# A hybrid decoder layer on 8 cores: the gates' product and POOL's merge take other places in their engines' order

**Trace summary.** The page is one execution under the profiler, slowest core; times in us unless marked ns, Lnnn a source line. Parts: engine busy times, 40 slices in busy tenths (PEclk is TensorE's granted clock), DMA queues, the critical chain, the costliest instruction groups (busy, mean ns, idle before and its releaser), DMA issues.

```text
span 661.9 us, 14342 instructions; the slowest of 8 cores (652.1 to 661.9 us)
## 1 busy us (share of the span) xinstructions
PE 553.7 (84%) x4375; PEld 396.8 (60%) x4375; DVE 446.0 (67%) x997; ACT 352.3 (53%) x838; POOL 171.4 (26%) x268
## 2 busy tenths in 40 slices
PE   1547994988799796998899988999798989998994
PEld 1336542776557673775666776678567756664661
DVE  5157465878767785688767896689668856754423
ACT  3466547545656466554755666646665556433221
POOL 7011101522402231022401441054204310231222
PEclk9869886798889896997979997999799989999998
DMA  7999999201113102130114111311221201011301
GB/s 122 191 166 159 165 155 180 72 28 42 51 34 137 42 31 80 46 117 24 48 34 160 33 34 64 131 51 30 80 84 31 80 2 48 18 53 33 128 1 67
DMA packets 30506, 50.50 MB, mean 76 GB/s; under 512 B 5946, under 2 KB 17821, under 8 KB 30432
## 3 DMA queue, kind: packets, MB, share of 16 engines
q1 hardware_dynamic: 14768, 35.38, 16.7%
q0 software_dynamic: 15664, 14.21, 16.5%
HBM read 50.63 MB, written 13.26 MB: 97 GB/s over the span
## 4 chain that ended last, share of the span: by engine, by line
PE 57%; issue 14%; DVE 13%; ACT 8%; POOL 3%; SPq 2%; DMA 2%; DVEq 1%; ACTq 0%; another core or an unknown queue 0%; POOLq 0%
PE pb L456 53%; DVE yx L1111 2%; DVE caccs L1119 2%; DVE og L1119 2%; ACT caccs L794 2%; DMA xb<-xp 2%; DVE yx L1116 1%; PE pt L479 1%; POOL mrgT L1557 1%; DVE tg L1119 1%; DVE ebn L1119 1%; DVE smp L1119 1%; DVE ATm L1111 1%; ACT ecums L794 1%; PE pt L607 1%
## 5 line engine op out<-in xcount | busy, mean ns | idle before, releaser
L456 PE MATMUL pb<-xnT,w_in_bf 128*128 128x256 bf16 (+1 forms) x1728 | 217.8, 280 | 21.7 <-DMA w_in_bf<-w_in 9.6
L456 PEld LDWEIGHTS pb<-xnT,w_in_bf 128*128 128x128 bf16 (+1 forms) x1728 | 170.6, 100 | 58.5 <-issue 28.3
L456 PE MATMUL pb<-w_in_bf,xnT 128*128 128x512 bf16 (+1 forms) x512 | 98.9, 335 | 12.5 <-ACT tg L794 7.6
L1119 DVE SCALAR_TENSOR_TENSOR caccs<-xbc_raw,prm,caccs 128x256 f32<-128x256 f32 x144 | 62.3, 488 | 36.4 <-ACT caccs L794 36.2
L1557 POOL TENSOR_TENSOR mrgT<-tg 128x256 bf16<-128x256 f32 x64 | 50.9, 795 | 137.9 <-DVE tg L1119 132.2
L456 PEld LDWEIGHTS pb<-w_in_bf,xnT 128*128 128x128 bf16 x512 | 40.8, 100 | 52.8 <-issue 19.9
L794 ACT ACTIVATE tg<-pb 128x512 f32<-128x512 f32 x64 | 38.1, 595 | 57.1 <-PE pb L456 46.1
L456 PE MATMUL pb<-wout,mrgT 128*128 128x512 bf16 x256 | 66.6, 421 | 2.2 <-POOL mrgT L1557 2.2
L1119 DVE SCALAR_TENSOR_TENSOR tg<-tg,pb 128x512 f32<-128x512 f32 x64 | 43.8, 684 | 31.9 <-PE pb L456 28.4
L456 PE MATMUL pb<-ogT,wbrg 128*128 128x256 bf16 x256 | 39.6, 279 | 13.4 <-DVE tg L1119 13.4
L456 PEld LDWEIGHTS pb<-wout,mrgT 128*128 128x128 bf16 x256 | 26.5, 106 | 38.7 <-issue 17.1
(11 more groups left out here) (226 smaller groups left out, 1004.4 us busy)
## 6 DMA issues: line engine op xcount, KB each, us to landing
xb<-xp SPq DMA_DIRECT2D x32, 512.0 KB, 4.3
yp<-xb SPq DMA_DIRECT2D x16, 512.0 KB, 2.8
w_in_bf<-w_in POOLq DMA_DIRECT2D x7, 1024.0 KB, 55.9
wout<-w_out POOLq DMA_DIRECT2D x2, 1024.0 KB, 66.7
w_in_bf<-w_in POOLq DMA_DIRECT2D x2, 768.0 KB, 19.6
ebn<-sgla SPq DMA_DIRECT2D x5, 256.0 KB
glas<-ebn SPq DMA_DIRECT2D x5, 256.0 KB
ebn<-sssm SPq DMA_DIRECT2D x5, 256.0 KB
```

The lines of the kernel that those rows point to most:

```text
L456: return e.matmul(out, lhsT=lhsT, rhs=rhs, start=start, stop=stop)
L1119: return e.scalar_tensor_tensor(out=out, in0=in0, scalar=scalar, in1=in1, op0=op0, op1=op1)
```

**Starting point.**

- time, median of 3 runs: 660.16 us (659.68 to 660.18)
- the profiled execution: its own time: 663.43 us
- its span, slowest of 8 cores: 661.9 us (the others 652.1 to 659.1)
- TensorE matmul busy (PE): 553.7 us, 84%
- VectorE busy (DVE): 446.0 us, 67%
- ScalarE busy (ACT): 352.3 us, 53%
- GpSimd busy (POOL): 171.4 us, 26%
- chain that ended last: PE, issue, DVE, ACT, POOL: 57%, 14%, 13%, 8%, 3%
- waits in total: POOL mrgT for DVE tg: 132.2 us, 49 times
- waits in total: ACT sqj for DVE yx: 27.0 us, 14 times
- waits in total: PE pb for DVE tg: 20.1 us, 11 times
- waits in total: ACT tg for POOL mrgT: 10.1 us, 8 times

**Computes.**

```python
hn = rmsnorm(x, norm_g)
q, k, v, g, a_lr, z, xbc, dt_raw, gate_a, gate_b = split(hn @ w_in)
o, S_new = gla_recurrence(qh, kh, vh, log_a, S0)
o = rmsnorm(o, gla_norm_g) * silu(g)
y, h_new = ssd_recurrence(xs_h, dt, A, Bh, Ch, h0)
y = rmsnorm((y + d_skip * xs_h) * silu(z), ssd_norm_g)
merged = sigmoid(gate_a) * (o @ w_br_gla) + sigmoid(gate_b) * (y @ w_br_ssd)
out = x + merged @ w_out          # then a final rmsnorm
```

**Change tried.** In steps 2 and 6 of the periods that hold both kinds of work, VectorE makes the gates' product right after `og`, ahead of the y chain, instead of behind it. POOL makes its merge ahead of the roots of the SSD norm (steps 2 and 6). The lines of the input norm's roots move in the text along with it, but in step 7 they stand ahead of the merge as before, so POOL's order there is unchanged.

```diff
@@ VectorE, y_phase, i % 4 == 2
                                 ins = stt(og[:, hs], b[:, hs], sm[:, 8 + h:9 + h], gt[:, hs], ALU.mult, ALU.mult)
                             ins.then_inc(*ogd.up(c))
+                            if 1 <= p:
+                                gate_mul(p, i)
                             e.wait_ge(*ymm.at(c))
...
-                    if 1 <= p <= NSC:
+                    if 1 <= p <= NSC and (i % 4 != 2 or p == NSC):
                         gate_mul(p, i)
@@ POOL, y_phase
+                    if i == 7 and p + 2 < NSC:
+                        input_rstd(2 * p + 5)
+                    if 1 <= p <= NSC:
+                        merge(p, i)
                     if p < NSC and i % 4 == 2:
                         e.wait_ge(*ysq.at(c))
...
-                    if i == 7 and p + 2 < NSC:
-                        input_rstd(2 * p + 5)
-                    if 1 <= p <= NSC:
-                        merge(p, i)
```

**Predicted.** The prediction took TensorE as the seldom idle engine of the gate phase. Over seven periods, 7 x 0.75 us gained in step 2 less 7 x 0.55 us lost in step 6 left 1.4 us: 659.0 us, range 655.5 to 663.0.

**After the run.** Change in run time: +2.2%.

The kernel with the change takes 675.42 us (674.68 to 676.71), against 660.17 us before: slower by the ratio 1.0221, 95% interval 1.0182 to 1.026, or 15.3 us. Spans are 669.3 to 675.2 us, and every core lost 13 to 19 us. In one execution of the kernel before (691.17 us) and one of the experiment with the filled wait (702.17 us) the cores of one die ran slower at a lower granted clock; ratios leave these out, and so does the time given for that experiment.

The account below looks back on a forecast made before the run.

Parts of the forecast that it names:

- The forecast loss of step 6: Step 6: the product delays the y chain, the tanh of step 7 and the following phase; 7 x 0.55 us lost.
- The forecast gain of step 2: Step 2: TensorE no longer waits 0.82 us for the product's bank; 7 x 0.75 us gained.
- The forecast's way to the slower side: Steps 2 and 6: SSD norm 0.65 us later, step 2 gains only 0.2 us; 662.6 us; slower by over 0.2%: 0.26.
- Every row of the forecast: Timeline rows for steps 2 and 6 before the change, from which the 0.82 us and 0.64 us waits were read.
- POOL's part: Step 2: the merge, queued behind the SSD norm's roots, releases the next tanh after 0.85 us of idle ScalarE; change removes this.

Follow-up runs that it names:

- the experiment with the filled wait: Whole change plus 8 overwritten 512-column matmuls in the odd chunk's wait for ATm, periods 1 to 3; 671.6 us, ratio 1.018 against the kernel before.

**Why the prediction was wrong.**

**The main cause.** In step 6 the y chain (SSD output, skip, gate) is on the path that sets the end: its squares on ScalarE stand ahead of the tanh of step 7, and that ahead of the next period. The change puts the gates' product in front of it. With the change in step 6 alone the kernel took 669.71 us against 660.63, 9.1 of the 15.3 us. With nothing of the change but 0.59 us of spare VectorE work in front of the y chain of step 6 it took 666.5 against 659.19 us, and the stretch from og of step 6 to the next period grew by 0.60 us in five of six periods.

**The forecast loss of step 6, 7 x 0.55 us = 3.9 us: right mechanism, too small.** In periods 1 to 6 the squares of the y chain came 0.82, 0.82, 1.62, 0.96, 1.31 and 1.62 us later (medians of the eight cores). The product is 0.59 us of it, and that is all the forecast had. Two terms were missing. The product also needs the tanh of step 6, which on ScalarE stands behind the convolution's SiLUs: VectorE waited 0.71 us for it in period 3, with the y chain ready. And the state multiplication of the y chain now runs beside POOL's merge and takes 0.64 instead of 0.41 us. Against this, POOL's earlier merge gave back 0.25 us in five periods and 1.3 us in period 6, which the forecast left out too. So the stretch from og to the next period grew by 0.57, 0.56, 1.37, 0.70, 1.06 and 0.31 us, 4.6 us in all. Period 7 was counted like the others, but there the product waits 1.25 us for branch matmuls, og's transposes then wait 4.31 instead of 2.93 us, TensorE runs at a granted clock of 0.50 for 4 us behind them, and from og to the end 3.9 us are lost. The mean granted clock of that stretch fell from 0.97 to 0.91; how much of the loss is the clock, no run tests.

**The forecast gain of step 2, 7 x 0.75 us = 5.3 us: this step failed.** The forecast took TensorE's wait for the product, 0.82 us in period 4, as time won, with the branch matmuls done by the time the product starts. The wait did shrink: TensorE's waits for the product fell from 20.1 to 4.9 us. But what TensorE needs next came little earlier. In periods 4 to 6 TensorE now waits 0.94 to 1.04 us for the tanh, which stands behind the y chain's squares on ScalarE, and the time from og to the masked scores of the odd chunk shortened by only 0.15 to 0.36 us, of which POOL's merge alone gives 0.27. The product's old place was free on VectorE, which waits there for the roots of the SSD norm: it stood idle 1.05 us in front of `yg` in these periods, and 1.64 us with the product gone from it.

In periods 1 to 3, which carry the decode samples' GLA work, VectorE began these scores 14.9, 14.8 and 15.4 us behind og before and 15.0 to 15.1 us after, so TensorE waits 2.2 us for them instead, and at a worse place. In two of these periods the low clock behind the old wait, 3.2 to 3.3 us, cost 0.1 to 0.2 us on most cores; now it falls on matmuls that nothing covers, which takes 7.57 in place of 5.89 us in 20 of 24 stretches. That this is the clock is shown twice: with that wait filled by matmuls whose result is thrown away all 24 went back to 5.89 us, and in the four others of the change itself the wait was as long and the clock stayed high. In period 7 the branch matmuls were not done: the product waited 2.91 us for them, with the y chain behind it, and the scores came 1.2 us later. With the change in step 2 alone the kernel took 665.28 us against 660.63, a loss of 4.65 us.

**The forecast's way to the slower side**, 662.6 us, was that the SSD norm comes late and makes VectorE late for the next chunk. The normed result did come 0.82 us later in step 3, but VectorE made the next masked scores within 0.4 us of before in periods 1 to 6. So lateness was not the price: in periods 1 to 3 the price was the clock, which the forecast left out, and it counted on a gain shrinking to 0.2 us and not on a loss.

**The rows.** Every row of the forecast came from period 4, and period 4 as a whole is 0.2 us shorter after the change: an x phase 0.75 us shorter hides its loss of 0.70 us in step 6. The larger losses are in periods 1, 2, 3, 5 and 7, with other work on VectorE and other waits.

**POOL's part** was right: the merge ahead of the roots frees the tanh. With POOL's new order and VectorE's old one the kernel took 657.29 against 660.63 us, a gain of 0.45%. VectorE's part has to be undone to have it.

**What to carry to other kernels.**

Before an operation goes ahead of another on an engine's list, ask what the overtaken one releases, and test whether that has slack: half a microsecond of spare work at that place answers it directly, and here 0.59 us put in came out as 0.60 us. A wait that ends earlier is worth only the distance to the next limit, read in the same period, and periods that carry other work need rows of their own. An operation with two producers on other engines, put ahead of one that is ready, makes the ready one wait as well.

**What the runs showed of the hardware.**

What a low clock costs depends on what else holds the work up at that place. In period 1 before the change the clock fell behind a wait of 3.30 us and the time to the masked scores was 15.76 to 15.86 us on most cores, against 15.64 us on the core where it did not fall; behind a wait of 2.24 us after the change it cost 1.68 us. In period 3 after the change TensorE was busy for 2.69 of 4.90 us ahead of the masked scores, and the granted clock was 0.65 in the mean of the next 3.6 us; in period 7 it was busy for 2.56 of 6.87 us, and then 0.50, the level of 1.2 GHz, for 4 us. With the wait filled the clock stayed at 1.00, 2.4 GHz. The same wait does not always bring it down: in 4 of the 24 stretches with an unfilled wait of that length it stayed at 1.00. The Trainium skill, "TensorE: Matmul & The Clock Gate", Part 1, says that a clock gate with these two levels follows how busy the array has been lately; these traces agree.

The multiplication `hT_f<-hT_f,ecums`, with two inputs in SBUF, took 0.40 to 0.42 us in all 16 chunks before, and 0.63 or 0.64 us in the 14 chunks of the changed kernel where POOL's merge, which reads SBUF, starts 0.37 us ahead of it. With step 2 or step 6 alone changed it is slow in that step alone. The Trainium skill, "SBUF — State Buffer", section "Who interferes with whom", says that such a VectorE instruction contends with a GpSimd instruction that reads SBUF; this trace agrees, at 0.23 us for each.
